# The last two expert quads in an order of their own, with down projections in column halves

**Trace summary.** One profiled execution on the slowest core, in us unless ns is written; L12 is line 12 of the kernel. 1 busy time (PEld: TensorE's weight loads), 2 busy tenths in 40 slices (PEclk: granted clock), 3 DMA queues, 4 the chain that ended last, 5 costly groups with the idle time before them and its releaser, 6 DMA issues.

```text
span 611.5 us, 6259 instructions
## 1 busy us (share of the span) xinstructions
PE 481.8 (79%) x2650; PEld 251.9 (41%) x2650; DVE 68.5 (11%) x195; ACT 84.9 (14%) x206; POOL 20.8 (3%) x38
## 2 busy tenths in 40 slices
PE   8999999999898478747766865786488549769895
PEld 7886555554262144214321521261135114314544
DVE  2002221340100000000000000000000000000233
ACT  5002133630000110001000100000000000000553
POOL 0107002000000000000000000000000000000000
PEclk9999999999998698679986888777889679879999
DMA  8996946648999999999999999999999999999301
GB/s 342 389 332 259 412 192 247 266 144 320 415 428 428 428 428 427 429 425 430 427 429 428 429 429 427 428 429 429 429 429 429 428 428 427 429 410 413 156 6 62
DMA packets 29209, 223.75 MB, mean 366 GB/s; under 512 B 4888, under 2 KB 5568, under 8 KB 18304
## 3 DMA queue, kind: packets, MB, share of 16 engines
q1 hardware_dynamic: 27616, 217.87, 85.7%
q0 software_dynamic: 1568, 5.52, 2.5%
HBM read 222.32 MB, written 1.06 MB: 365 GB/s over the span
## 4 chain that ended last, share of the span: by engine, by line
PE 50%; DMA 43%; SPq 2%; DVE 2%; issue 1%; ACT 1%; DVEq 0%; ACTq 0%
DMA ring<-in_w_up 17%; PE psum L1167 14%; DMA ring<-in_w_gate 14%; DMA ring<-in_w_down 12%; PE psum L933 7%; PE psum L1137 5%; PE psum L972 5%; PE psum L1284 5%; PE psum L1148 3%; PE psum L937 2%; SPq L337 2%; PE psum L914 2%; PE psum L1249 1%; PE psum L1072 1%; PE psum L904 1%
## 5 line engine op out<-in xcount | busy, mean ns | idle before, releaser
L1167 PE MATMUL psum<-ring,bias_area 128*32 128x512 f32 x1216 | 170.2, 714 | 104.5 <-DMA ring<-in_w_down 49.9
L1167 PEld LDWEIGHTS psum<-ring,bias_area 128*32 128x32 f32 x1216 | 44.5, 127 | 203.9 <-issue 202.5
L1148 PEld LDWEIGHTS psum<-pool_area,h_sb 128*128 128x128 f32 x256 | 62.6, 333 | 13.5 <-issue 12.7
L1148 PE MATMUL psum<-pool_area,h_sb 128*128 128x128 f32 x256 | 63.5, 404 | 0.2 <-DVE pool_area L815 0.2
L933 PE MATMUL psum<-hT,ring 128*128 128x256 f32 x192 | 42.0, 380 | 0.8 <-ACT hT L418 0.8
L933 PEld LDWEIGHTS psum<-hT,ring 128*128 128x128 f32 x192 | 36.3, 190 | 6.3 <-ACT hT L418 1.0
L1249 PE MATMUL psum<-qk_area,pool_area 128*128 128x512 f32 x64 | 29.4, 601 | 7.2 <-DVE qk_area L830 7.2
L1137 PE MATMUL psum<-ring,bias_area 128*32 128x512 f32 x272 | 31.8, 596 | 2.6 <-ACT bias_area L523 1.4
L972 PE MATMUL psum<-ring,hT 128*128 128x512 f32 x64 | 29.9, 603 | 0.0
L1284 PE MATMUL psum<-ring,bias_area 128*128 128x512 f32 (+1 forms) x80 | 27.7, 507 | 0.0
L914 PEld LDWEIGHTS psum<-hT 128*128 128x128 f32 x132 | 17.8, 208 | 15.3 <-issue 14.3
(11 more groups left out here) (169 smaller groups left out, 290.1 us busy)
## 6 DMA issues: line engine op xcount, KB each, us to landing
ring<-in_w_down SPq DMA_DIRECT2D x32, 2048.0 KB, 16.1
ring<-in_w_gate SPq DMA_DIRECT2D x31, 2048.0 KB, 19.5
ring<-in_w_up SPq DMA_DIRECT2D x30, 2048.0 KB, 18.9
ring<-in_w_in SPq DMA_DIRECT2D x3, 2048.0 KB, 17.7
ring<-in_w_out SPq DMA_DIRECT2D x2, 2048.0 KB, 10.1
ring<-in_w_ple_gate SPq DMA_DIRECT2D x2, 2048.0 KB, 18.2
ring<-in_w_in SPq DMA_DIRECT2D x2, 1024.0 KB, 7.2
x_sb<-in_x SPq DMA_DIRECT2D x2, 512.0 KB, 3.7
```

The lines of the kernel that those rows point to most:

```text
L1148: last = pe.matmul(psum[:, 6 + half, P * (c % 4):P * (c % 4) + P], eighths(h_sb, t, c), select[:, t, :, :], start=(t == 0), stop=(t == 1))
L1167: last = pe.matmul(psum[SLOTS * e:SLOTS * e + SLOTS, bank, :], lhsT[:, SLOTS * e:SLOTS * e + SLOTS], slots[e][:, lo:lo + 512], start=start ...
```

**Timings so far.**

- median of 3 runs: 614.08 us
- profiled execution, its own time / its span: 613.33 us / 611.5 us
- mean granted TensorE clock: 0.892 of full
- TensorE busy (PE): 481.8 us, 79%
- weight queue (q1): 217.87 MB, 85.7% of 16 engines' span
- VectorE / ScalarE busy: 68.5 / 84.9 us
- chain that ended last: PE 50%, DMA 43%

**Reference program.**

```python
def reference(x, ...):            # x 1 x 256 x 1024 f32, one layer
    h = rms_norm(x, g_mix)
    z = h @ w_in                                         # q, k, v, u
    x = x + concat(attention(q, k, v), pool_mixer(u)) @ w_out
    x = x + hier_moe(rms_norm(x, g_ffn))                 # 32 experts, 1024 -> 512 -> 1024, top 2 of one group
    gate = sigmoid(rms_norm(x, g_ple) @ w_ple_gate)      # 1024 x 1024
    x = x + (p @ w_ple_proj) * gate
    return rms_norm(x, g_final)

def hier_moe(h):
    for every expert:
        hid = silu(h @ w_gate) * (h @ w_up) * routing_weight
        y = y + hid @ w_down
```

**Patch.** The last two quads leave the common step function. Their units come in the order gate, up of one quad, gate, up of the other; then for each half of the 1024 output columns two units of down of each quad (rows of 512 values in place of 1024) and one unit of `w_ple_gate`. TensorE works in that order: both quads' hidden rows are kept, each column half is scattered as its slices are done, copied out, transposed, and multiplied with its four chunks of the gate, which now add up in all five pieces' banks over the two halves. The filler matmuls between the parts of the last down are gone. ScalarE takes the copies, gains and squares of tile 1, VectorE the copies and gains of tile 0. The diff, cut to its core:

```diff
-PIECES = ((0, 0, 512, 0), (0, 512, 1024, 1), (1, 0, 512, 2), (1, 512, 768, 3), (1, 768, 1024, 0))
+PIECES = ((0, 0, 512, 0), (0, 512, 1024, 2), (1, 0, 512, 4), (1, 512, 768, 5), (1, 768, 1024, 7))
+LAST = [(kind, q, part) for q in range(QUADS_PER_STEP) for kind in ("gate", "up") for part in range(QUAD)]
+for half in range(2):
+    LAST += [("down", q, (half, part)) for q in range(QUADS_PER_STEP) for part in range(2)] + [("ple", half, 0)]
...
+        last_hiddenT = [hiddenT, pool_area[:, 768:1280].rearrange("p (c s) -> p c s", c=4)]
+        last_scatterT = [scatterT, pool_area[:, 1280:1536]]
...
+        sliced_down = a["w_down"][0].rearrange("g (q i e) (c p) (h n) -> (g q) h i p (e c) n", i=2, e=QUAD // 2, p=P, h=2)
...
+            for kind, q, part in LAST:
+                position = last_position(kind, q, part)
+                slot, quad = position % RING, (STEPS - 1) * QUADS_PER_STEP + q
+                sp.wait_ge(ring_free, position + 1)
+                if kind == "ple":
+                    sp.dma_start(unit(slot).rearrange("p (i n) -> p i n", i=2), w_ple_gate[q]).then_inc(slot_in[slot], 16)
+                elif kind == "down":
+                    sp.dma_start(unit(slot).rearrange("p (r n) -> p r n", r=8), sliced_down[quad, part[0], part[1]]
+                                 ).then_inc(slot_in[slot], 16)
+                else:
+                    sp.dma_start(unit(slot), (whole_gate if kind == "gate" else whole_up)[quad, part]
+                                 ).then_inc(slot_in[slot], 16)
...
             load_table(ACT.Sqrt)
-            for t in range(TILES):
-                act.wait_ge(main_s["scattered"], 2 * EXPERTS // QUAD - 1 + t)
-                act.copy(half_of(x_sb, t, 1), psum[:, 2 * t + 1, :]).then_inc(copied_act, 1)
-            for t in range(TILES):
-                act.wait_ge(turned_ps, 8 + 2 * t + 2)
-                by_gain(2, gateT[:, 4:8, t * P:(t + 1) * P], 5 + 2 * t, first_chunk=4).then_inc(turned_act, 1)
-            for t in range(TILES):
-                for half in range(2):
-                    square(2, t, half, half_of(x_sb, t, half), *((summed, 4 + t + 1), (copied_act, t + 1))[half])
+            for half in range(2):
+                act.wait_ge(slice_ps, 2 * half + 1)
+                act.copy(down_sb[:, 0:512], psum[:, 6, :]).then_inc(slice_act, 1)
+                act.wait_ge(slice_added, 2 * half + 2)
+                act.copy(half_of(x_sb, 1, half), psum[:, 2 + half, :]).then_inc(copied_act, 1)
+                act.wait_ge(turned_ps, 8 + 2 * half + 2)
+                by_gain(2, gateT[:, 4 * half:4 * half + 4, P:2 * P], (5, 3)[half], first_chunk=4 * half
+                        ).then_inc(turned_act, 1)
+                for t in range(TILES):
+                    square(2, t, half, half_of(x_sb, t, half), (summed, copied_act)[t], (4 + half + 1, half + 1)[t])
+            for t in range(TILES):
                 root_of(2, t)
             load_table(ACT.Sigmoid)
...
+            for half in range(2):
+                dve.wait_ge(slice_ps, 2 * half + 2)
+                dve.tensor_copy(down_sb[:, 512:1024], psum[:, (7, 6)[half], :]).then_inc(slice_vec, 1)
+                dve.wait_ge(slice_added, 2 * half + 1)
+                dve.tensor_copy(half_of(x_sb, 0, half), psum[:, half, :]).then_inc(summed, 1)
+                dve.wait_ge(turned_ps, 8 + 2 * half + 1)
+                by_gain(2, gateT[:, 4 * half:4 * half + 4, 0:P], (4, 1)[half], first_chunk=4 * half
+                        ).then_inc(turned_vec, 1)
...
-            moe_step(STEPS - 1, main_s, slot_in, ring_free, 0, "last")
...
+            for q in range(QUADS_PER_STEP):
+                n = (STEPS - 1) * QUADS_PER_STEP + q
+                pe.wait_ge(main_s["selected"], n + 1)
+                gather(0).then_inc(main_s["gath_ps"], 1)
+                gather(1).then_inc(main_s["gath_ps"], 1)
+                pe.wait_ge(main_s["sel_ready"], n + 1)
+                for t in range(TILES):
+                    last = pe.matmul(psum[:, 5, P * t:P * t + P], weighted[:, t, :, :], ident, start=True, stop=True)
+                last.then_inc(main_s["scat_ps"], 1)
+                pe.wait_ge(main_s["xT_vec"], n + 1)
+                for bank, kind, ready in ((4, "gate", "gate_ps"), (5, "up", "up_ps")):
+                    experts = [arrived_last(kind, q, e) for e in range(QUAD)]
+                    if kind == "up":
+                        pe.wait_ge(main_s["scat_sb"], n + 1)
+                    for c in range(8):
+                        if c == 4:
+                            pe.wait_ge(main_s["xT_act"], n + 1)
+                        for e in range(QUAD):
+                            last = pe.matmul(psum[SLOTS * e:SLOTS * e + SLOTS, bank, :],
+                                             xT[:, c, SLOTS * e:SLOTS * e + SLOTS], experts[e][:, 512 * c:512 * c + 512],
+                                             start=(c == 0), stop=(c == 7), skip_group_check=True)
+                    last.then_inc(main_s[ready], 1)
+                    stay_warm(7, 1).then_inc(ring_free, QUAD)
+                pe.wait_ge(main_s["hid_ready"], n + 1)
+                for c in range(4):
+                    last = pe.transpose(psum[:, 4, P * c:P * c + P], hidden[:, P * c:P * c + P], ident)
+                last.then_inc(main_s["hidT_ps"], 1)
+                pe.wait_ge(main_s["hidT_sb"], n + 1)
+            def down_slice(q, half, bank):
+                rows = [arrived_last("down", q, (half, part)) for part in range(2)]
+                for c in range(4):
+                    for e in range(QUAD):
+                        lo = 512 * (4 * (e % 2) + c)
+                        last = pe.matmul(psum[SLOTS * e:SLOTS * e + SLOTS, bank, :],
+                                         last_hiddenT[q][:, c, SLOTS * e:SLOTS * e + SLOTS], rows[e // 2][:, lo:lo + 512],
+                                         start=(c == 0), stop=(c == 3), skip_group_check=True)
+                        if (q, half, c, e) == (1, 0, 0, 0):
+                            last.then_inc(ring_free, 2)
+                return last
+            def add_slice(q, half):
+                for t in range(TILES):
+                    last = pe.matmul(psum[:, 2 * t + half, :], last_scatterT[q][:, t * P:(t + 1) * P],
+                                     down_sb[:, 512 * q:512 * q + 512], start=False, stop=False, skip_group_check=True)
+                    if q == QUADS_PER_STEP - 1:
+                        last.then_inc(slice_added, 1)
+            def turn_last(half):
+                for t in range(TILES):
+                    pe.wait_ge((summed, copied_act)[t], (4 + half + 1, half + 1)[t])
+                    for c in range(4 * half, 4 * half + 4):
+                        last = pe.transpose(psum[:, ((4, 5), (1, 3))[half][t], P * (c % 4):P * (c % 4) + P],
+                                            pairs(x_sb, t, c), ident)
+                    last.then_inc(turned_ps, 1)
+            def open_gate(half):
+                w_g = arrived_last("ple", half, 0).rearrange("p (c n) -> p c n", c=4)
+                pe.wait_ge(turned_vec, 4 + half + 1)
+                for t, lo, hi, bank in PIECES:
+                    if t:
+                        pe.wait_ge(turned_act, 4 + half + 1)
+                    for c in range(4):
+                        last = pe.matmul(psum[:, bank, 0:hi - lo], gateT[:, 4 * half + c, t * P:(t + 1) * P],
+                                         w_g[:, c, lo:hi], start=(half + c == 0), stop=(half == 1 and c == 3),
+                                         skip_group_check=True)
+                    if half:
+                        last.then_inc(open_ps, 1)
+            for half in range(2):
+                down_slice(0, half, 6).then_inc(slice_ps, 1)
+                if half == 0:
+                    down_slice(1, half, 7).then_inc(slice_ps, 1)
+                pe.wait_ge(slice_act, half + 1)
+                add_slice(0, half)
+                if half == 1:
+                    down_slice(1, half, 6).then_inc(slice_ps, 1)
+                pe.wait_ge(slice_vec, half + 1)
+                add_slice(1, half)
+                turn_last(half)
+                open_gate(half)
```

More of the change, by code:

```diff
@@ L218, in layer_kernel @@
         x_added, copied_act = sem("x_added"), sem("copied_act")
+        slice_ps, slice_act, slice_vec, slice_added = map(sem, ("slice_ps", "slice_act", "slice_vec", "slice_added"))
         main_s = {n: sem("m_" + n) for n in names}
@@ L246, in comes_by_part, with last_position @@
         def comes_by_part(stage, q, kind):
-            if stage == "first":
-                return q == 0 or (q == 1 and kind == 0)
-            return stage == "last" and q == QUADS_PER_STEP - 1 and kind == 2
+            return stage == "first" and (q == 0 or (q == 1 and kind == 0))
+        def last_position(kind, q, part):
+            return FIRST_EXPERT_UNIT + (STEPS - 1) * STEP_UNITS + LAST.index((kind, q, part))
```

(84 more changed lines are left out.)

**After the run.** The kernel now needs 0.65% less time.

The changed kernel takes 610.21 us (median of 4 runs, 609.98 to 610.6) beside 614.49 for the kernel before in the same comparison: ratio 0.9935, 95% interval 0.9919 to 0.995, so 4.3 us less by the medians. The profiled execution has a span of 608.2 us at a mean granted clock of 0.887. The traces differ by less than the medians, 3.3 us (611.5 to 608.2), because the kernel before was profiled in one of its quicker executions (613.33 us).

The account below looks back on a forecast made before the run. The weight stream was to bound the kernel up to 543.6 us, then TensorE, with ScalarE following to a last sigmoid at 599 against 604.6: 614.1 - 5.6 = 608.5, said as 608.8 us, range 605.5 to 612.5.

Parts of the forecast that it names:

- the half of the gate's matmul hides behind the end of the stream: Last stretch of TensorE: half of the gate, 13.8 of 27.52 us, runs while the remaining down slices land.
- It moves work into TensorE's waits: Whole change: no bytes and few instructions move, work fills TensorE's waits; TensorE ends 9.3 us earlier, 5.6 us saved.
- the landing: End of the weight stream: the first column half's last down slice lands at 543.6 us, where up's last unit had.
- its way to the other side: Down rows of 2 KB at 320 GB/s instead of 428: four awaited units land 6.6 us later, about 615 us.
- The stream was also to end where it did: Weight stream: its end was to stay unchanged, as the change moves no bytes.
- TensorE's terms: TensorE after 543.6 us: slice about 5.5, scatter 3.5, transposes and gains 1.5, half gate 13.8, giving 568; then second half.
- the second half's sum: TensorE from 568 to 595.3 us: slices 7, scatters 3.5, copies 1.5, transposes and gains 1.5, gate 13.8.
- ScalarE follows late: After TensorE's end at 595.3 us, ScalarE's per-piece work puts its last sigmoid at about 599, against 604.6 before.
- table changes: ScalarE at the end: three table changes of 1.3 us, partly exposed, besides about 3 us per full piece.
- small losses: Allowance on the total: 608.5 us raised to 608.8.

**Why the prediction was right in time, and where its account was wrong.**

**The main cause.** The kernel became 4.3 us faster (ratio 0.9935, 0.9919 to 0.995) because two things left TensorE's last stretch, behind which everything waits: the branch over the further passes (a wait, a register load and an `If` that is not entered) and the filler matmuls. With nothing but these two taken out of the kernel before, its order kept, it took 610.93 us (0.9938, 0.9914 to 0.9963), which is not to be told from the changed kernel's 610.21. With nothing but the branch put back behind the last scatter the changed kernel took 614.06 us, ratio 1.0006 (0.9996 to 1.0015): no gain is left.

The two hide each other. Without the fillers the last part of down starts 3.3 us earlier (564.41 against 567.72), but TensorE then takes 7.2 us to pass the branch and not 4.35, and the clock falls behind it. Without the fillers alone the kernel before took 613.71 us (0.9993, 0.9978 to 1.0009), no gain, and without the branch alone 612.9 (0.9984, 0.9975 to 0.9994). By the medians the branch costs 1.0 us in the old order with fillers, 2.8 without them (613.71 to 610.93), and 3.9 in the new order (614.06 to 610.21). The new order itself gains nothing that these runs can show: 614.06 against 613.71 with the branch at the end and no fillers, 610.21 against 610.93 with neither. The second pair is four runs each, and its intervals leave room for up to 2 us.

**Right: the half of the gate's matmul hides behind the end of the stream.** The prediction had 13.8 us moved there; the trace has 13.99, from 556.45 us on, and with this half alone put back behind the last down slice the kernel took 616.44 us, 6.2 more. But those 6.2 us mostly pay for the new order's own costs: without them it is 5.5 us slower than the old order without fillers and branch (610.93).

**Wrong: what the change removes.** "It moves work into TensorE's waits" was the prediction's whole account of the change. That is the step that failed. It named neither the branch nor the fillers, both of which leave TensorE's last stretch with the change, and which by themselves give most of the 4.3 us: 3.0 by the medians (613.93 to 610.93), 3.8 by the ratio 0.9938. Its sum came out nearly right because it laid the new path end to end from the last landing, and that path has no branch in it; the gain was then credited to the moved work alone.

**Mis-sized: the landing.** The prediction let the slice that TensorE waits for land at 543.6 us, where the last unit of up had landed. TensorE could start it at 545.9. The cause is how the down halves are read, in rows of 2 KB: while they moved, the stream gave 382 to 386 GB/s in place of 422 to 429, and with continuous rows of 16 KB put in their place the slice started at 543.7 and the kernel took 1.4 us less. The prediction had this mechanism only as its way to the other side, at 320 GB/s. The stream was also to end where it did; its last packets moved between 573 and 574 us before and between 576 and 577 after, but no work waited for them, since the slices of the second half began at 570.4 without a wait.

**Nearly right: TensorE's terms.** Slice 5.5 against 5.35 measured (5.2 to 6.3 in the five traces that have it), scatter 3.5 against 3.63, half of the gate 13.8 against 14.0; the second half's sum 27.3 against 28.2. Part of this is in the reading: the lines it was taken from give 3.8 us for a warm slice (16 instructions in 1.92 us) and 3.7 for the scatters of a half, and not 3.5 for each; the warm slices took 3.6, the second half's scatters 4.0 together. TensorE was to end at 595.3 and ended at 598.6: 2.3 us of landing, 0.9 of the second half, 0.1 of the first.

**Nearly right: ScalarE follows late.** The last sigmoid was to start 3.7 us behind TensorE's end (599 against 595.3), and started 2.7 behind. The prediction blamed table changes among others. With two of them left out the kernel gained only 0.45 us: ScalarE and VectorE take turns on each piece, about 3 us for a full one, while TensorE delivers one in 3.5. Of the two table changes left out, the first ran while VectorE was busy (592.46 to 593.74 us), so ScalarE would have waited anyway; without the second the third piece's sigmoid starts sooner, but VectorE takes it up at 597.30, where it took it up at 597.10 in the changed kernel. In the changed kernel TensorE's lead over the old one, 6.0 us at its end, is 3.3 at the last sigmoid.

**The time.** 608.8 us forecast, range 605.5 to 612.5, against 610.21. By the shift from the kernel before, 5.3 us were forecast and 4.3 measured. The misses partly cancel: TensorE ended 3.3 us later than forecast, ScalarE followed 1.0 us closer, and 0.3 us had been added for small losses; a further 1.0 us lies between the shift of the traces (3.3) and that of the medians.

What stays open: how the 5.5 us between the new order without the moved half of the gate (616.44 us) and the old order without fillers and branch (610.93) divide. The reading in 2 KB rows was worth 1.4 us in the changed kernel; the two extra exposed copies, ScalarE's following and the slice at the low clock are seen in the trace, but weren't taken out one by one. Nor were the wait, the register load and the `If` that make up the branch: they were moved and left out together.

**What to carry to other kernels.**

When a change rewrites the last stretch of a kernel, list what it takes out of the stretch by its side (branches, register loads, fillers) before crediting the new order; one run that puts each back alone is cheap. Here an `If` that is not entered cost nothing to be seen where its engine waited for data later anyway, and 1.0 to 3.9 us where that engine's work ends the kernel, by how much of it the work just ahead covers. And work moved ahead of the end of a stream should be weighed against what the rearrangement costs on the far side: here 14 us moved, 6.2 came back, and 5.5 had been spent.

**What the runs showed of the hardware.**

- TensorE's passing of the branch that is not entered (wait, register load and `If`) is seen in the profile as idle time with no releaser. Counted from the start of the last matmuls ahead of it to the first instruction behind it, it took 4.35 us in the kernel before (570.55 to 574.90) and 4.29 in the changed kernel with the branch at the end (581.39 to 585.68), but 7.2 in the kernel before without fillers (567.24 to 574.40) and 7.6 where the changed kernel has it (455.37 to 462.92), both with the weight stream at full rate at their start (in the kernel before it was running out, with the branch at the end it was over). What it exposes is what the matmuls ahead of it don't cover: 0.69 us behind four scatters of 3.67 us together, 2.31 behind two of 1.98.
- In each of these four passings one packet of 16 KB of the instruction queue (q8) moves, at 572.4 us in the kernel before, 571.8 without fillers, 583.2 with the branch at the end, 460.3 in the changed kernel (each to 0.1 us). The first instruction behind the branch follows it by 2.4 to 2.6 us in all four; the packet itself comes 1.8 to 2.0 us after the start of the matmuls ahead in the two short passings, and 4.5 to 5.1 us after it in the two long ones. So what is longer under the weight stream lies ahead of the packet or in it. In the changed kernel, with no branch there, no such packet moves from 580 to 588 us. The Trainium skill's "Runtime: NRT & Kernel Launch", section "Instruction fetch mechanics", says that a taken branch whose target lies outside the two pages at hand forces a fetch by DMA before execution goes on. The traces agree as far as they go, if the jump over the body of an `If` that isn't entered is such a branch, which no trace shows; that the fetch is what makes the gap, and that it queues behind the weights where the gap is longer, was not tried alone.
- The same amount of bytes in 2 KB rows, 4 KB apart, moved at 382 to 386 GB/s and in continuous rows of 16 KB at 422 to 429, with 2 MB to a transfer and the DMA engines busy throughout in both. The last down of the kernel before, in rows of 4 KB, lies between, at 409 to 412 GB/s from 546 to 560 us. The Trainium skill's "DMA: Bandwidth & Descriptors", section "Specifications", puts the least transfer for full rate at 512 B; here rows of 2 KB stayed 10% under those of 16 KB, and the measurement decides.
- A gap in TensorE's work was paid a second time in the clock in these: behind 3.49 us the transposes took 3.69 us in place of 2.19 at a granted 0.50; behind 2.31 us, transposes and another 0.40, a half gate took 15.69 in place of 13.99, at 0.50 from 588 to 591 us; behind 3.15 us the last part of down took 3.12 in place of 1.92 and the scatter after it 5.36 in place of 3.67. It was not always: behind 2.85 us in the kernel before without fillers the last part of down took its 1.92 us at full clock.
